# Attention in a streaming encoder layer: where the inverse row sums are spread and copied

**Trace summary.** The page is one execution under the profiler, slowest core; times in us unless marked ns, Lnnn a source line. Parts: engine busy times, 40 slices in busy tenths (PEclk is TensorE's granted clock), DMA queues, the critical chain, the costliest instruction groups (busy, mean ns, idle before and its releaser), DMA issues.

```text
span 1071.0 us, 15302 instructions; the slowest of 8 cores (1065.7 to 1071.0 us)
## 1 busy us (share of the span) xinstructions
PE 1059.3 (99%) x6012; PEld 888.9 (83%) x6012; DVE 672.7 (63%) x991; ACT 388.1 (36%) x607; POOL 267.7 (25%) x215
## 2 busy tenths in 40 slices
PE   8999999999999999999999999999999999999998
PEld 6688888888888888888888888778887769999998
DVE  4798637667575765687777776856785874333213
ACT  5543333433434344331244446513225454200002
POOL 0014232322313223004133344503042770100000
PEclk9999999999999999999999999999999999999999
DMA  8112321542344254796266552113757545888883
GB/s 267 61 40 79 118 79 42 175 138 97 120 147 131 76 177 138 240 306 220 98 192 195 173 168 85 59 64 121 196 186 213 177 150 166 283 282 283 273 286 126
DMA packets 70399, 172.14 MB, mean 161 GB/s; under 512 B 6836, under 2 KB 26364, under 8 KB 67428
## 3 DMA queue, kind: packets, MB, share of 16 engines
q1 hardware_dynamic: 69424, 168.66, 48.8%
q10 hardware_dynamic: 904, 2.51, 0.8%
HBM read 141.79 MB, written 30.47 MB: 161 GB/s over the span
## 4 chain that ended last, share of the span: by engine, by line
PE 84%; DVE 7%; issue 1%; ACT 1%; DVEq 0%; ACTq 0%
PE psum L634 60%; PE psum L834 15%; DVE head_root L1913 3%; PE psum L960 3%; PE psum L901 1%; PE psum L931 1%; PE psum L915 1%; PE psum L966 1%; PE psum L806 1%; PE psum L1019 1%; DVE k_t L1915 1%; DVE k_t L1929 1%; DVE h L1549 1%; DVE k_t L1889 0%; ACT head_root L1354 0%
## 5 line engine op out<-in xcount | busy, mean ns | idle before, releaser
L634 PE MATMUL psum<-h,up_hi 128*128 128x512 f32 x616 | 190.3, 389 | 0.0
L634 PE MATMUL psum<-h,gate_hi 128*128 128x512 f32 x560 | 172.5, 389 | 0.2 <-DVE silu_gate L1645 0.2
L634 PE MATMUL psum<-operand,unit_hi 128*128 128x512 f32 x448 | 138.4, 390 | 0.1
L634 PEld LDWEIGHTS psum<-h,up_hi 128*128 128x128 f32 x616 | 115.5, 188 | 24.8 <-DVE h L1507 0.9
L634 PEld LDWEIGHTS psum<-h,gate_hi 128*128 128x128 f32 x560 | 105.0, 188 | 22.5 <-issue 0.6
L1748 DVE SCALAR_TENSOR_TENSOR x<-psum,x 128x512 f32<-128x512 f32 x144 | 97.6, 687 | 36.7 <-PE psum L634 26.3
L634 PE MATMUL psum<-h,up_lo 128*128 128x512 f32 x304 | 118.3, 389 | 0.0
L634 PE MATMUL psum<-h,gate_lo 128*128 128x512 f32 x280 | 108.9, 389 | 0.0
L634 PEld LDWEIGHTS psum<-operand,unit_hi 128*128 128x128 f32 x448 | 83.7, 188 | 18.5 <-issue 0.9
L634 PE MATMUL psum<-operand,unit_lo 128*128 128x512 f32 x224 | 87.2, 389 | 0.0
L834 PE MATMUL psum<-h_own,plain 128*128 128x136 f32 x608 | 75.3, 279 | 0.0
(11 more groups left out here) (285 smaller groups left out, 2115.1 us busy)
## 6 DMA issues: line engine op xcount, KB each, us to landing
plain<-plain_units SPq DMA_DIRECT2D x64, 512.0 KB, 5.0
w_raw<-plain_units SPq DMA_DIRECT2D x29, 512.0 KB, 5.0
operand<-hidden_parts SPq DMA_DIRECT2D x12, 1024.0 KB, 7.6
up_raw<-ffn_units SPq DMA_DIRECT2D x22, 512.0 KB, 4.8
gate_raw<-ffn_units SPq DMA_DIRECT2D x20, 512.0 KB, 4.5
hidden_differences<-t_rows SPq DMA_DIRECT2D x8, 1024.0 KB, 7.7
operand_raw<-hidden_differences SPq DMA_DIRECT2D x16, 512.0 KB, 6.0
unit_raw<-ffn_units SPq DMA_DIRECT2D x64, 128.0 KB, 4.0
```

Of the source, the lines that this page charges most:

```text
L634: mm = pe.matmul(out, w, m, start=first and n == 0, stop=last and n == 2, skip_group_check=onto)
```

**Timings so far.**

| what | value |
|---|---|
| median of 3 runs | 1074.92 us (1069.73 to 1237.41) |
| profiled execution, its own time | 1072.77 us |
| its span, slowest core (all cores) | 1071.0 us (1065.7 to 1071.0) |
| PE busy | 1059.3 us, 99% |
| DVE busy | 672.7 us, 63% |
| ACT busy | 388.1 us, 36% |
| POOL busy | 267.7 us, 25% |
| granted TensorE clock | 0.995 to 1.0 on all cores |

**Computes.**

```python
def band_sink_attention(q, k, v, bias, valid, sink):          # branch A: 8 query heads, 2 key heads
    s = jnp.einsum('bnqkgd,bnskd->bnkgqs', q, k).astype(jnp.float32) * scale + bias
    s = jnp.where(valid[None, :, None, None], s, NEG)
    ...
    m = jnp.maximum(s.max(axis=-1, keepdims=True), sk)
    p = jnp.exp(s - m)
    w = p / (p.sum(axis=-1, keepdims=True) + jnp.exp(sk - m))
    return jnp.einsum('bnkgqs,bnskd->bnqkgd', w.astype(v.dtype), v)

def forgetting_attention(q, k, v, f_q, f_k, q_pos, k_pos):     # branch B: 8 heads
    ...
    s = jnp.einsum('bqhd,bshd->bhqs', q, k).astype(jnp.float32) * scale + decay
    s = jnp.where((k_pos[None, :] <= q_pos[:, None])[None, None], s, NEG)
    w = jax.nn.softmax(s, axis=-1)
    return jnp.einsum('bhqs,bshd->bqhd', w.astype(v.dtype), v)

def merge_branches(h, o_a, o_b, w_a, w_b, w_gate, w_out):
    ...
    g_a, g_b = jnp.split(jax.nn.sigmoid(h @ w_gate), 2, axis=-1)
    return (g_a * y_a + g_b * y_b) @ w_out
```

**Modification.** On TensorE, `spread(i)` moves from between the last turns of item i and the second half of its fill to behind that half, directly ahead of `weigh(i)`. On ScalarE, the copy `spread_read(i)` moves behind the first head's exponential of item i + 1.

```diff
@@ TensorE, attention() @@
                     for h in range(2):
                         for n in range(per_head):
                             turn(i, per_head * h + n)
-                        if h:
-                            spread(i)
                         fill(i + 1, h)
+                    spread(i)
                     weigh(i)
@@ ScalarE, attention() @@
                 for i in range(N_ITEMS):
                     for h in range(2):
                         copies(i, h)
+                    if i + 1 < N_ITEMS:
+                        exponents(i + 1, 0)
                     spread_read(i)
                     if i + 1 < N_ITEMS:
-                        for h in range(2):
-                            exponents(i + 1, h)
+                        exponents(i + 1, 1)
                         loads_beside(i + 1)
```

**Outcome.** Run time stayed within half a per cent, up by 0.38%.

| | before | after |
|---|---|---|
| median | 1071.49 us (13 runs) | 1076.12 us (13 runs) |
| range | 1069.67 to 1237.41 | 1073.3 to 1245.83 |
| ratio, 95% interval | | 1.0038 (1.0027 to 1.0049) |
| profiled execution, its own time | 1072.77 us | 1075.03 us |
| spans of the cores | 1065.7 to 1071.0 us | 1068.5 to 1073.2 us |

The change made the kernel slower by 0.38% of 1071.49, 4.1 us (2.9 to 5.3). The far ends of both ranges are disturbed executions, which the ratio leaves out. The clock is no part of it: 0.997 to 1.0 of full speed was granted on every core after the change.

A forecast was written before the change was run, and what follows sets the result against it. The prediction took TensorE as the limit. Sixteen items at 0.38 to 0.44 us make 6.5 us, of which 5.6 stay after absorption; added to about 1072 us, this gave 1078 us, range 1073 to 1084.

The forecast's parts named there:

- TensorE sets the pace and no work goes away: Where the change acts, TensorE is the limit, busy all 13.00 us of a branch B stretch; no work is removed.
- Branch B loses 0.44 us an item: In branch B the 1.15 us exponential precedes ScalarE's copy, so value products start at 872.02 instead of 871.58.
- the way over the copy: Before the value products: spread drain 0.07 us, copy 0.23, two hand-overs of 0.04 each; TensorE stands still about 0.38.
- About two of sixteen waits are absorbed: Where VectorE is late anyway, about two items' waits cost nothing, so 5.6 us of 6.5 stay.
- The other side: At the spread, gate products now cover waits for VectorE's late reciprocals: 1071 us, not slower; no separate chance given.
- Nothing is given back by the later second exponential: On ScalarE the second exponential comes up to half a microsecond later, but its turns come over 2 us after it.
- The sum: Over sixteen items, 0.38 to 0.44 us each make 6.5; 5.6 stay, added to about 1072, giving 1078 us.

**Why the prediction was right, with one term too large.**

**The main cause.** The value products wait for ScalarE's copy of the spread, which the gate products no longer hide. They don't read that copy; the wait keeps them from writing into the PSUM bank that ScalarE is reading. With both moves made, sixteen such waits stop TensorE for 6.3 us together (core 4), of which part is won back elsewhere, and the kernel loses 0.38%, 4.1 us. With both moves kept, but the spread in another PSUM bank so that no such wait is needed, it ran at 0.9976 (0.9967 to 0.9986) of the time before. From value products to value products a branch A item took 4.42 us before, 4.67 with the change, 4.12 without the wait; a branch B item 6.48, 6.92 and 6.19.

**TensorE sets the pace and no work goes away: right.** The instruction counts are the same, and the chain of a branch A item lay wholly on TensorE before.

**Branch B loses 0.44 us an item, by the exponential ahead of the copy: right.** It was 6.48 before and 6.92 after. ScalarE's move alone also gave 6.92; TensorE's move alone gave 6.73. The forecast put the exponential of 1.15 us in the place where the copy had started. Item 7, the last of branch A, has that long exponential ahead of its copy too: it lost 0.40, and the forecast had it among those that lose 0.38.

**Branch A and the last three items lose 0.38 us each, for the way over the copy: the term that was mis-sized; 0.25 was measured, in items 0 to 6 and the last three.** The way itself was sized well. In the changed kernel the spread starts at 825.79, its slot of 0.27 us ends at 826.06, and the value products start at 826.45, 0.39 us later. What the forecast left out shows in the chain of waits, here of the kernel before (core 0):

```profile
825.00 0.27 PE psum L941 x4
825.27 1.12 PE psum L960 x8
826.39 0.62 PE psum L931 x16
```

and of the kernel with TensorE's move alone (core 5):

```profile
819.62 0.98 PE psum L960 x8
820.59 0.29 PE psum L941 x4
820.88 0.02 issue
820.91 0.24 ACT inv_cols L1417
821.14 0.04 issue
821.19 0.69 PE psum L931 x16
```

The chain counts a group from the end of the one before it to its own end, and after a stop from its own start. From 820.88 to 821.19 TensorE waits 0.30 us; the spread counts 0.02 more than before, and the value products 0.07 more. These 0.07 are the part of their row that the gate products' end had covered; the row itself lasts 0.69 in both kernels. Together they are the 0.39 us again. But the eight gate products (counts are the trace's records) take 0.98 us behind the turns, and took 1.12 behind the spread. That gives back 0.14, and 0.39 less 0.14 is 0.25. The forecast took the durations of groups of products as fixed when their neighbours changed.

**About two of sixteen waits are absorbed where VectorE is late, 0.9 us: right in size.** An undisturbed core loses 4.84 us from item 0 to the merge (core 7), the mean core 3.79, so 1.05 us are absorbed. Before, single items ran long on seven of the eight cores (7.84 us for the twelfth interval on core 0, where the regular ones take 6.48); after the change that interval took 6.92 on every core. The lists of waits of all cores, one profile of each kernel, name two parts. TensorE stood still at gate and output products for VectorE's copies for 0.4 us a core before, and for 0.04 after. The other part is the next step.

**The other side, that the spread used to hold TensorE back for VectorE's late reciprocals: it happens, and is too small to turn the result.** Before, the spread waited for a reciprocal on five of the eight cores, for 0.6 to 1.2 us in all; after the change on none. That is 0.5 us as a mean, about half of what was absorbed. TensorE's move is what does it: with that move alone one core still waited, for 0.2 us, and with ScalarE's move alone five cores did, for 0.3 to 1.2. The copy's wait costs far more than that.

**Nothing is given back by the later second exponential, and nothing lost: right.** With TensorE's move alone both exponentials start behind the late copy, and the items still grew by no more than the wait.

**The sum.** It was 5.6 us on top of 1072, so 1078; measured were 4.1 us, and 1076.12. Its terms before absorption, eleven items at 0.38 and five at 0.44, add up to 6.4 and not to 6.5. Ten items, each 0.13 too high, are 1.3 us of the difference of 1.5; the absorbed part, 1.05 where 0.9 was taken, is most of the rest.

**What to carry to other kernels.**

Before you move a producer closer to its consumer, look at what ran between them: if another engine has a copy to make there, the work in between was hiding it. A wait that exists only because two results share a PSUM bank is a cost of placement; put the short-lived one elsewhere, and the order of the work matters less. And where an engine serves a waiting one, what stands ahead of the service in its queue counts unless something still covers it: with ScalarE's move alone 0.61 us of exponential was hidden under 1.12 us of gate products, and 1.15 was not.

**What the runs showed of the hardware.**

The same products take different times behind different neighbours. The table gives, in branch A, what each group counts in the chain of waits, from the end of the group before it to its own end (after a stop, from its own start):

| group, branch A | before | after | whole change without the wait |
|---|---|---|---|
| 8 gate products, 128x136 | 1.12 us behind the spread | 0.98 behind the turns | 0.98 |
| 4 spread products, 68x68 | 0.27 | 0.29, then the stop | 0.27 |
| 16 value products, 98x68 | 0.62 behind the gate products | 0.69 behind a stop | 0.47 behind the spread |

Without the wait the three groups take 0.29 us less than before (1.12 + 0.27 + 0.62 against 0.98 + 0.27 + 0.47). The 0.14 at the gate products belong to the order, as they come with the wait too. Which group they are booked to depends on the count: by starts, the turns give the way free after 0.24 us where they took 0.33 (824.60 to 824.93 before, 824.48 to 824.72 after), and the gate products after 1.07 where they took 1.12. Whether the 0.15 us at the value products come from their new neighbour or from the absent wait was not tried.

The value products behind a stop count 0.22 us more than those behind the spread without one (0.69 against 0.47). The timeline splits this. Without the stop they begin at 822.41, 0.17 us ahead of the spread's end at 822.58, and that overlap is what a stop takes away. The other 0.04 to 0.05 lie in their own row, 0.65 us where it is 0.69. In that shorter row the first weight load begins ahead of the first product, at 822.35. In the changed kernel, behind a stop, both begin together (at 860.18), but so they do in the kernel before, where nothing stops TensorE (the first product starts at 826.32 too):

```profile
826.32 0.55 PEld L931 LDWEIGHTS psum<-probs_t,va_tok 98*64 98x64 f32 x16
```

So a stop alone does not decide whether the load comes ahead.

The Trainium skill, TensorE: Matmul & The Clock Gate, section "Step-by-step: what each phase is for", says that TensorE can pull a weight load ahead of products in flight, and that an isolated product can't hide its drain. The load at 822.35 and the overlap of 0.17 us agree with it. Why the load comes ahead behind the spread, and not behind the gate products, no run here shows.
